# Sample rows of two value chunks as one float32 product on four column groups

## The diff under test

The sample job of the second and of the third chunk becomes the first job of its chunk. It multiplies the unsplit float32 x (`x_own`, 4 columns) with the unsplit float32 weights in `w_raw`. Contraction step k goes to column group k modulo 4, so four partial sums arise in PSUM, at partitions 0, 32, 64 and 96. VectorE adds them with one copy and three additions, where it had one copy and one addition. The first chunk's sample job stays as it was. A load into `w_raw` that overwrites the weights of one of the two chunks waits for that chunk's sample job.

```diff
 def jobs_of():
 
-    jobs = [("V", c, t) for c in range(3) for t in range(NT)]
+    jobs = [("V", 0, t) for t in range(NT)]
+    jobs += [("V", c, t) for c in (1, 2) for t in (NT - 1, *range(NT - 1))]
...
     def chunk_end(c):
 
-        return job_at[("V", c, NT - 1)] + 1 if c < 3 else job_at[("K", 2 * (c - 3) + 1, 2)] + 1
+        return job_at[("V", c, NT - 1 if c == 0 else NT - 2)] + 1 if c < 3 else job_at[("K", 2 * (c - 3) + 1, 2)] + 1
...
                 if n >= 4:
                     sp.wait_ge(sem("w_lo_ready"), n - 3)
+                if 8 <= n < 16:
+                    sp.wait_ge(sem("projected"), job_at[("V", c - 1, NT - 1)] + 1)
...
                 if kind == "V":
-                    if q == 0:
+                    if m and q == NT - 1:
                         pe.wait_ge(sem("w_lo_ready"), 4 * (m + 1))
                     if q < NT - 1:
                         for k in range(KT):
                             last = values(m, q, k, bank)
+                    elif m:
+                        for k in range(KT):
+                            rows = slice(32 * (k % 4), 32 * (k % 4) + DEC_SEQ)
+                            last = nc.tensor.matmul(pp[rows, bank, 0:V_COLS[m]], x_own[:, k, HALO + OWN:T],
+                                                    w_raw[:, k // 2, k % 2, 0:V_COLS[m]], start=(k < 4), stop=(k >= 4))
...
                 nc.vector.tensor_copy(to, pp[0:DEC_SEQ, bank_of(n), 0:V_COLS[c]]).then_inc(sem("sample_added"), 1)
-                dve.wait_ge(sem("sample_added"), 2 * c if c else 1)
-                nc.vector.tensor_tensor(to, pp[32:PACK, bank_of(n), 0:V_COLS[c]], to, ALU.add).then_inc(sem("dve_evac"), 1)
+                parts = (32,) if c == 0 else (32, 64, 96)
+                for i, r in enumerate(parts):
+                    dve.wait_ge(sem("sample_added"), (0, 1, 5)[c] + i + 1)
+                    nc.vector.tensor_tensor(to, pp[r:r + DEC_SEQ, bank_of(n), 0:V_COLS[c]], to, ALU.add)\
+                        .then_inc(sem("dve_evac" if r == parts[-1] else "sample_added"), 1)
...
             sample_values(0, v_a[:DEC_SEQ, NT - 1, :])
+            sample_values(1, sample_rows(1))
...
             sample_scaled(1)
+            sample_values(2, sample_rows(2))
             for n in range(12, 16):
                 split_w(n)
             sample_scaled(2)
```

More of the change, by code:

```diff
@@ L489, in _ @@
             pool.wait_ge(sem("act_evac"), 2 * (NT - 1))
-            pool.wait_ge(sem("sample_added"), 5)
+            pool.wait_ge(sem("sample_added"), 9)
             for t, r0 in ((NT - 2, 0), (NT - 1, OWN)):
@@ L1352, in sample_values, with sample_rows @@
                 nc.vector.tensor_copy(to, pp[0:DEC_SEQ, bank_of(n), 0:V_COLS[c]]).then_inc(sem("sample_added"), 1)
-                dve.wait_ge(sem("sample_added"), 2 * c if c else 1)
-                nc.vector.tensor_tensor(to, pp[32:PACK, bank_of(n), 0:V_COLS[c]], to, ALU.add).then_inc(sem("dve_evac"), 1)
+                parts = (32,) if c == 0 else (32, 64, 96)
[3 more added lines that the diff above has]
+                        .then_inc(sem("dve_evac" if r == parts[-1] else "sample_added"), 1)
+            def sample_rows(c):
+                return v_b[:DEC_SEQ, NT - 1, (c - 1) * V_COLS[c]:c * V_COLS[c]]
             def sample_scaled(c):
-                to = v_b[:DEC_SEQ, NT - 1, (c - 1) * V_COLS[c]:c * V_COLS[c]]
-                sample_values(c, to)
                 wait_evacuated(dve, job_at[("V", c, NT - 1)])
-                nc.vector.tensor_scalar(to, to, rstd[:DEC_SEQ, NT - 1:NT], None, ALU.mult).then_inc(sem("sample_added"), 1)
+                nc.vector.tensor_scalar(sample_rows(c), sample_rows(c), rstd[:DEC_SEQ, NT - 1:NT], None, ALU.mult)\
+                    .then_inc(sem("sample_added"), 1)
             for t in range(NT - 1):
```

## The computation

```python
z = jnp.einsum('btd,de->bte', rmsnorm(x, g), w_in)
aq, ak, av, af, bq, bk, bv = jnp.split(z, SPLIT_POINTS, axis=-1)
```

## Baseline

| | us |
|---|---|
| time, median of 3 runs | 416.77 (415.95 to 418.73) |
| time of the profiled execution | 416.02 |
| its span on the slowest core (core 1) | 414.3 |
| TensorE busy | 397.9 (96%) |
| VectorE busy | 182.0 (44%) |
| ScalarE busy | 138.1 (33%) |
| mean granted TensorE clock, core 1 | 0.988 of full speed |

### Its profile

How to read it: one execution, slowest core, us unless ns; L and a number is a source line. 1 busy time by engine, 2 the same in 40 slices (tenths; PEclk the granted TensorE clock), 3 DMA queues, 4 the chain that set the end, 5 groups by cost and what they waited for, 6 DMA issues and landing times.

```text
span 414.3 us, 8767 instructions; the slowest of 8 cores (409.6 to 414.3 us)
## 1 busy us (share of the span) xinstructions
PE 397.9 (96%) x3615; PEld 376.6 (91%) x3615; DVE 182.0 (44%) x565; ACT 138.1 (33%) x326; POOL 46.9 (11%) x85
## 2 busy tenths in 40 slices
PE   6998999999999999998999899899999999999986
PEld 6998999999999999776777658899999999999986
DVE  2583043032541111677882651376656556100174
ACT  3552856130030000455653324354333333211161
POOL 2330080030010002054211000000000000000000
PEclk9899999999999999996999999999999999999999
DMA  7948931325251229349999933999988888889401
GB/s 191 287 140 223 301 102 47 94 74 170 89 169 39 72 76 263 119 136 257 303 323 322 327 153 119 302 339 362 312 289 288 290 278 263 271 290 303 169 0 55
DMA packets 29319, 84.99 MB, mean 205 GB/s; under 512 B 4004, under 2 KB 11368, under 8 KB 27872
## 3 DMA queue, kind: packets, MB, share of 16 engines
q1 hardware_dynamic: 27552, 75.08, 57.1%
q0 software_dynamic: 1584, 9.34, 7.5%
q10 hardware_dynamic: 144, 0.02, 0.1%
HBM read 82.93 MB, written 1.49 MB: 204 GB/s over the span
## 4 chain that ended last, share of the span: by engine, by line
PE 84%; DMA 6%; DVE 5%; issue 1%; SPq 1%; ACT 1%; DVEq 0%; ACTq 0%
PE pp L980 34%; PE pp L612 27%; DMA x_in<-in_x_t 4%; PE pp L663 4%; PE pp L991 2%; PE pp L743 2%; PE pp L827 2%; PE pp L798 2%; PE pp L772 2%; PE pp L637 1%; DMA keep<-in_keep 1%; PE pp L844 1%; DVE probs L1503 1%; PE pp L807 1%; DMA w_raw<-in_w_kv 1%
## 5 line engine op out<-in xcount | busy, mean ns | idle before, releaser
L612 PE MATMUL pp<-x_hi,w_hi 128*128 128x344 f32 (+1 forms) x144 | 46.6, 324 | 0.0
L612 PE MATMUL pp<-x_hi,w_lo 128*128 128x344 f32 (+1 forms) x144 | 46.0, 319 | 0.0
L612 PE MATMUL pp<-x_lo,w_hi 128*128 128x344 f32 (+1 forms) x144 | 45.9, 319 | 0.0
L980 PE MATMUL pp<-xg,table 128*128 128x134 f32 x368 | 43.5, 277 | 0.0
L980 PEld LDWEIGHTS pp<-xg,table 128*128 128x128 f32 x368 | 42.8, 189 | 0.0
L612 PE MATMUL pp<-w_hi,x_lo 128*128 128x256 f32 (+1 forms) x136 | 38.3, 282 | 0.0
L612 PE MATMUL pp<-w_hi,x_hi 128*128 128x256 f32 (+1 forms) x136 | 38.2, 281 | 0.0
L612 PE MATMUL pp<-w_lo,x_hi 128*128 128x256 f32 (+1 forms) x136 | 38.2, 281 | 0.0
L1291 ACT ACTIVATE conv<-up,taps 128x134 f32<-128x134 f32 x44 | 21.7, 498 | 49.2 <-DVE up L1749 49.2
L1154 ACT ACTIVATE probs<-probs,neg_max 128x1024 f32<-128x1024 f32 (+1 forms) x16 | 15.0, 936 | 62.6 <-DVE neg_max L1503 62.6
L980 PE MATMUL pp<-xg,tw_l 128*128 128x134 f32 x288 | 34.0, 277 | 0.0
(11 more groups left out here) (278 smaller groups left out, 722.8 us busy)
## 6 DMA issues: line engine op xcount, KB each, us to landing
table<-in_w_up SPq DMA_DIRECT2D x22, 512.0 KB, 6.2
tw_l<-in_w_up SPq DMA_DIRECT2D x16, 512.0 KB, 6.5
w_raw<-in_w_kv SPq DMA_DIRECT2D x20, 256.0 KB, 5.8
x_in<-in_x_rows SPq DMA_DIRECT2D x8, 512.0 KB, 9.5
table<-forget_rows SPq DMA_DIRECT2D x8, 512.0 KB, 10.6
table<-in_w_down SPq DMA_DIRECT2D x8, 512.0 KB, 4.5
x_in<-in_x_t SPq DMA_DIRECT2D x6, 514.0 KB, 9.2
table<-in_w_out SPq DMA_DIRECT2D x6, 512.0 KB, 21.8
```

The source lines that it names most:

```text
L612: ins = nc.tensor.matmul(out, a[p], b[q], start=first and part == 0, stop=last and part == 2)
L980: last = nc.tensor.matmul(out, slot_of(i)[:, k, :], moving[:, k, :], start=(first and k == 0), stop=(last_part and k == kn - 1))
```

## Forecast, written ahead of the run

The prediction took TensorE's products to bound the kernel where the change acts; two sample jobs saving 0.94 us each gave 1.9 us, 416.8 to 414.9 us, range 413.4 to 416.8 us, with 0.91 for within 1%.

## Timing with the edit

The kernel needs nearly the same time, 0.41% less.

The changed kernel takes 415.1 us (median of 19 runs, lowest 413.54), the kernel before beside it 417.71 us (19 runs). The ratio is 0.9959, with a 95% interval of 0.994 to 0.9977: 0.41% faster, which on 416.77 us is 1.7 us, and by the interval 1.0 to 2.5 us. The medians alone are 2.6 us apart; the ratio leaves out slow executions, such as one of 469.26 us in which the cores of one die showed granted clocks of 0.81 to 0.87.

What follows compares the result with a forecast made beforehand.

Steps and rivals of the forecast that it cites:

- what bounds the stage: Chain of waits from 60.40 to 86.84 us: only TensorE products, 22.70 us for eight tiles and 1.87 us for sample rows.
- the 1.9 us that it summed: Second and third chunk's sample jobs: 0.94 us saved on each, both on the chain, 416.8 to 414.9 us.
- the cause: Two sample jobs of 1.87 us: each becomes eight float32 matmuls of 256 columns, in turn on four column groups.
- the saving of a job: Second and third chunk's sample jobs: eight matmuls take 0.93 us instead of 1.87 us, saving 0.94 us each.
- 16 such matmuls elsewhere: Sum over the cached values: 16 matmuls with 256 columns on four groups take 1.86 us, 116 ns each.
- what was added lies off the chain: VectorE's extra operations fit its waits; fourth chunk's weights are ready near 78 us, first needed near 86 us.
- The strongest objection: Sample jobs: few stationary columns prevent overlap, eight matmuls take 3.4 to 4.3 us, about 421 us; 0.03 for over 1% slower.

## Looking back

### Why the prediction was right, and which term was off

- **Right: what bounds the stage.** The prediction said that the chain between 60 and 87 us is nothing but TensorE's products, so that what a sample job loses comes off the time. The diagonal job, three float32 products of ones with a diagonal matrix of the row factors, follows the third chunk. The stretch from the end of the first chunk's sample job to the end of the diagonal job shrank from 50.88 to 49.47 us, by 1.41 us, and the kernel by 1.7 us (1.0 to 2.5 us by the interval). The predicted 414.9 us lies 0.2 us from the median of 415.1 us, which is closer than the prediction earned: the interval of the kernel's time can't tell the 1.9 us that it summed from the 1.41 us on the chain.
- **Right: the cause.** The main cause of the outcome is the form of the product: eight float32 matmuls that overlap on four column groups take 0.98 us where 16 float32r matmuls of the split parts took 1.87 us, twice on the chain. With all eight in one column group a job took 3.55 us and the kernel was slower than before, by a ratio of 1.0101. With the new form in the old order the stretch was 49.49 us, as short as with the full change. With the new order and the old product it was 50.87 us, the old value within 0.01 us, and the ratio 0.9991 (0.996 to 1.0023). The Trainium skill, page "TensorE: Matmul & The Clock Gate", section "Measured speedup vs the span model", gives 2.38 times for three column tiles with 512 columns; four groups here, with 256 float32 columns, gave 3.6 times, the same kind of overlap.
- **Mis-sized: the saving of a job.** The prediction priced a job at 0.93 us from 16 such matmuls elsewhere, 116 ns each, saved 0.94 us twice, and summed 1.9 us. Measured are 0.98 us for the job (0.89 us saved) and 0.19 us more for the eight tiles behind it, 22.89 instead of 22.70 us. That nets 0.70 us a job and 1.41 us in all. Of the 0.24 us by which a job's saving was too high, 0.19 us are a term that the sum didn't have, the longer time of the tiles behind, and 0.05 us come from scaling by 116 ns, which spreads a fixed part over the matmuls. By an estimate, a matmul of 256 float32 columns is 429 ns (the diagonal job's three matmuls take 1.73 us, 577 ns each at 344 columns, times 256/344). Eight on four groups would then be 0.86 us if nothing else counted, and 0.12 us of the 0.98 us are beyond that. The 16 matmuls elsewhere, also on four groups, would be 1.72 us and took 1.86 us, 0.14 us beyond, so this part hardly grows with their number. With the 0.19 us behind the job it makes about 0.3 us a job, beside the 0.70 us that a job brings.
- **Right: what was added lies off the chain.** The new order holds back the loads of the fourth chunk's weights until the third chunk's sample job is done, and the prediction put these weights ready near 78 us, well ahead of their use. They were split by 73.74 us and used at 87.74 us. The idle time of VectorE at a sample job turned into idle time at ScalarE's split, worth nothing either way.
- **The strongest objection** was that column groups with only four stationary columns wouldn't overlap, at about 421 us. They overlapped, 3.55 us on one group against 0.98 us on four. What the objection describes is the kernel with one column group, and by its ratio of 1.0101 that one comes to 421.0 us on 416.77 us.
- **What stays open** is the cause of the fixed part. The part behind a job appeared after float32 products of 4 stationary columns on four groups, of 4 columns on one group and of 36 columns, always 0.19 to 0.21 us. It appeared before float32r tiles and, with the new product in the old order, before the diagonal job, which is float32 (1.93 instead of 1.73 us). It did not appear behind the float32r product of 36 columns (22.70 us). It is therefore neither the number of groups in use, nor the order, nor the change of type alone. Nor are few stationary columns enough, as these rows of the chain before show:

```profile
99.86 0.87 PE pp L659 x8
100.73 3.67 PE pp L663 x32
...
115.68 3.67 PE pp L663 x32
```

  L659 is four float32 transposes of 128 columns with 8 stationary columns. At 1.70 ns a column they show no part ahead, and the query job behind them takes 3.67 us, as the one behind float32r products does. The Trainium skill, page "TensorEngine Tiling (Array Packing)", section "Key Properties", says that a change of the tiling mode drains TensorE, and the section "Available Configurations" of that page lists a mode of two tiles of 64 columns. By that rule float32 products of 4 and of 36 columns would both count as parts of the array, and the pipeline would empty at both ends of a job. The traces would agree with this if float32r products and transposes always take the whole array; no run here used a float32 product of more than 64 stationary columns in this place, so it is argued, not shown.

### What to carry to other kernels

A thin product (few rows against many weights) that is split into parts for precision may be cheaper unsplit: put the contraction steps in turn on four column groups, so that the slow float32 matmuls overlap, and add the four partial sums elsewhere. Here that was 0.98 us instead of 1.87 us, while the same product on one group cost 3.55 us. Count about 0.3 us a job for entering and leaving this form. By an estimate from these figures, where a step cost 0.23 us in the split form (1.87 us for eight) and 0.11 us in the new one (0.86 us for eight), it pays from three contraction steps on; no run here had fewer than eight. Where the unsplit operand lives only for a while, order the jobs so that the product comes while it is there; that reordering cost nothing here. The weights whose loads it holds back were ready 14 us before their use.

### What the runs showed of the hardware that wasn't expected

- Leaving the new float32 product costs time in the job behind it. The timeline of weight loads of the changed kernel shows it at the second chunk (start, duration, operation, idle time before):

```profile
38.20 0.55 PEld L638 LDWEIGHTS pp<-w_raw,x_own 128*4 128x4 f32 x16 [0.22 <-issue]
39.18 0.19 PEld L615 LDWEIGHTS pp<-w_hi,x_hi 128*128 128x128 f32 x1 [0.43 <-DVE v_a L1364]
39.29 0.19 PEld L615 LDWEIGHTS pp<-w_lo,x_hi 128*128 128x128 f32 x1
```

  The loads run ahead within a job, but the first one of a new kind is preceded by 0.22 us of idle time on the way in and 0.43 us on the way out, while in a steady row of tiles they start every 0.11 to 0.12 us. The releaser named, an addition on VectorE, isn't the cause: the same 0.43 us stands at 63.05 us, ahead of the third chunk's tiles, with an instruction of ScalarE named, and in the kernel with one column group with none ("issue").
- The granted clock can fall in the same place of a kernel on one core and not on another. In one execution of the kernel with the new order and the old product, TensorE stood idle for 2.01 us ahead of the sample jobs on one core and for 1.82 us on another. Both then got the lower clock for a time, and two sample jobs took 5.53 us. On the other six cores, idle for at most 1.29 us, they took 3.81 to 4.00 us. But in a second execution a core idle for 1.74 us kept the full clock (3.98 us), and so did one idle for 2.19 us at this place in the kernel with 36 columns on one group. So the idle time just ahead doesn't decide it alone. That is 1.55 us in one place, more than the change takes off the chain, and a reason to read such a stage from several cores.
